# First LayerNorm with spread parameter rows ahead of the transposes, sums in PSUM, reordered mixers

### What does this kernel compute?

```python
h = layer_norm(x, ln_in_g, ln_in_b)
z = h @ w_in                       # 2048 -> 4096: lru_x | lru_g | conf_v | conf_g, 1024 each
a_in  = causal_conv4(lru_x)
a_out = gelu(lru_g) * rg_lru(a_in, ...)      # gates 16 x (64x64), scan over time
b_c   = causal_depthwise_conv31(conf_v * sigmoid(conf_g))
b_out = silu(layer_norm(b_c, conf_ln_g, conf_ln_b))
mix   = concat(a_out, b_out) @ w_out         # 2048 -> 2048
h = layer_norm(ALPHA * h + mix, ln1_g, ln1_b)
h = layer_norm(ALPHA * h + hier_moe(h), ln2_g, ln2_b)   # 32 experts, top-1 group, top-2 experts
```

### What does the change do?

The gain and shift of the first LayerNorm arrive as one row each; TensorE multiplies them by a column of ones into all eight PSUM banks. VectorE applies them to the rows from there, before the transposes. ScalarE rounds each turned bank to the high part and VectorE subtracts from PSUM for the low part. The short series for the decay and the four-tap convolution add up in PSUM. The orders of the mixers' steps and of the output projection's halves are changed.

```diff
+OUT_ORDER = [(0, 1), (1, 1), (0, 0), (1, 0)] + [(n, half) for n in range(2, OUT_CHUNKS) for half in (1, 0)]
+OUT_LAST = [2 * len(IN_ORDER) + OUT_ORDER.index((n, 0)) + 1 for n in range(OUT_CHUNKS)]
+OUT_BANK = (0, 6, 4, 2)
+LRU_BANK = (6, 6, 7, 6)
...
             def load_chunk(i, src):
-                if i >= RAW:
-                    sp.wait_ge(w_lo_ready, 2 * (i - RAW) + 2)
+                before_i = i - RAW
+                if before_i >= len(IN_ORDER):
+                    sp.wait_ge(w_lo_ready, OUT_LAST[before_i - len(IN_ORDER)])
+                elif before_i >= 0:
+                    sp.wait_ge(w_lo_ready, 2 * before_i + 2)
...
-            pool.dma_start(gain0, io["ln_in_g"].partition_broadcast(P)).then_inc(gain_here[0], 16)
-            pool.dma_start(shift0, io["ln_in_b"].partition_broadcast(P)).then_inc(gain_here[0], 16)
...
-            for f in range(0, 4 * TT, 2):
-                pool.wait_ge(hi_act, f // 2 + 1)
-                part = bank_part(f)
-                ins = nc.gpsimd.tensor_tensor(part_lo[part], h_in_t[part], part_hi[part], ALU.subtract)
-            ins.then_inc(h_lo_ready, 1)
...
+            for dst, name, here in ((gain0, "ln_in_g", ln0_here[0]), (shift0, "ln_in_b", ln0_here[1])):
+                act.dma_start(dst, io[name].unsqueeze(0)).then_inc(here, 16)
...
+            for f in range(4 * TT):
+                act.wait_ge(h_turned, f + 1)
+                nc.scalar.copy(part_hi[bank_part(f)], bank_tile(f)).then_inc(hi_act, 1)
...
-            even_banks(h_in_t, h_turned, ht_act, N_G0, N_B0, split=True)
-            upper_w(0)
-            upper_w(1)
+            upper_halves(0, 2)
             act.wait_ge(params_turned, 1)
...
+            conf_square()
+            upper_w(30)
             lru_decays(2)
-            conf_square()
+            conf_deviation()
             lru_root(2)
-            upper_halves(30, 31)
+            upper_w(31)
             lru_gelu(2)
-            conf_deviation()
-            lru_decays(3)
...
             ins.then_inc(conf_done, 1)
+            upper_w(first_out)
+            lru_decays(3)
+            upper_w(first_out + 1)
+            lru_root(3)
+            lru_gelu(3)
...
+            wide_gain = psum[:, 0:4, :].rearrange("p n c -> p (n c)")
+            dve.wait_ge(ln0_spread[0], 1)
             for t in range(TT):
-                standardise(t, t + 1, rows).then_inc(norm_ready, 1)
+                dve.wait_ge(var_ready, t + 1)
+                m = step(V.scalar_tensor_tensor(out=rows[:, t, :], in0=rows[:, t, :], scalar=moments[:, t, 0:1], in1=wide_gain,
+                                                op0=ALU.subtract, op1=ALU.mult))
+            for t in range(TT):
+                dve.wait_ge(root_ready, t + 1)
+                link(V.reciprocal(rstd[:, t:t + 1], rstd[:, t:t + 1]))
+                dve.wait_ge(ln0_spread[1], 1)
+                for c in range(4):
+                    cols = slice(c * 512, (c + 1) * 512)
+                    V.scalar_tensor_tensor(out=rows[:, t, cols], in0=rows[:, t, cols], scalar=rstd[:, t:t + 1], in1=psum[:, 4 + c, :],
+                                           op0=ALU.mult, op1=ALU.add).then_inc(h0_ready, 1)
+            for f in range(4 * TT):
+                dve.wait_ge(hi_act, f + 1)
+                part = bank_part(f)
+                V.tensor_tensor(part_lo[part], bank_tile(f), part_hi[part], ALU.subtract).then_inc(h_lo_ready, 1)
...
-            odd_banks(h_in_t, h_turned, ht_vec, N_G0, N_B0, split=True)
-            dve.wait_ge(hi_vec, 4)
-            for f in range(1, 4 * TT, 2):
-                part = bank_part(f)
-                ins = V.tensor_tensor(part_lo[part], h_in_t[part], part_hi[part], ALU.subtract)
-            ins.then_inc(h_lo_ready, 1)
...
-            for t in range(TT):
-                m = step(V.tensor_tensor(rows[:, t, :], rows[:, t, :], gain0, ALU.mult))
-            dve.wait_ge(vec, m)
-            for t in range(TT):
-                m = step(V.tensor_tensor(rows[:, t, :], rows[:, t, :], shift0, ALU.add))
...
+            series = psum[:, 7, 400:400 + CT]
...
             def lru_conv(i):
-                m = taps([a_in[:, b, c] for c in range(2)], lru_in[:, b], R_LCW, R_LCB, LRU_TAPS - 1, i)
+                partial = [psum[:, LRU_BANK[i], c * SEQ:(c + 1) * SEQ] for c in range(2)]
+                m = taps(partial, lru_in[:, b], R_LCW, R_LCB, LRU_TAPS - 1, i)
...
             lru_drive(0)
+            lru_back(0)
             lru_conv(1)
-            lru_back(0)
             m = conf_conv(3)
...
+            lru_drive(1)
             lru_conv(2)
-            lru_drive(1)
...
             ins.then_inc(conf_normed, 1)
+            lru_back(2)
+            dve.wait_ge(w_used, 2 * len(IN_ORDER))
+            dve.wait_ge(conf_done, 1)
+            split_mix(CT, CT)
             lru_drive(3)
             lru_back(3)
-
-            dve.wait_ge(w_used, 2 * len(IN_ORDER))
             dve.wait_ge(lru_done, PAIRS)
             split_mix(0, CT)
-            dve.wait_ge(conf_done, 1)
-            split_mix(CT, CT)
...
+            for n in range(2):
+                pe.wait_ge(ln0_here[n], 16)
+                for c in range(4):
+                    ins = mm(psum[:, 4 * n + c, :], ones[0:1, :], (gain0, shift0)[n][:, c * 512:(c + 1) * 512], True, True)
+                ins.then_inc(ln0_spread[n], 1)
...
+            for f in range(4 * TT):
+                pe.wait_ge(h0_ready, f + 1)
+                turn_bank(f, f, h_turned)
...
             for i, (q, j) in enumerate(IN_ORDER):
-                project(i)
+                project(i, conf_variance if (q, j) == ("g", 2) else None)
+                if i == 0:
+                    turn_params()
...
                 elif (q, j) == ("x", 3):
+                    conf_mean()
                     lru_gates(2)
-                    pe.wait_ge(conv_ready, 1)
-                    channel_mean(6, conv).then_inc(mean_ready, 1)
...
-            for n in range(OUT_CHUNKS):
+            for j in range(2 * len(IN_ORDER), 2 * (len(IN_ORDER) + OUT_CHUNKS)):
+                n, half = out_chunk(j)
```

More of the change, by code:

```diff
@@ L95, in copies_before @@
     return sum(copies(seat[1]) for seat in SEATS[:x])
-N_G0, N_B0, N_G1, N_B1 = (i * KD for i in range(4))
-ROWS_N = 4 * KD
+N_G1, N_B1 = (i * KD for i in range(2))
+ROWS_N = 2 * KD
 R_LCW = 0
@@ L218, in build @@
         square = square_flat.rearrange("p (c t) -> p c t", c=CT)
-        gain0, shift0 = conv_flat, square_flat
+        gain0, shift0 = conv_flat[0:1, :], square_flat[0:1, :]
         conf_rstd = tmp(SEQ)
@@ L255, in build @@
         norm_here = sem("norm_here")
-        norm_turned = sem("norm_turned")
+        ln0_here = [sem(f"ln0_here{i}") for i in range(2)]
+        ln0_spread = [sem(f"ln0_spread{i}") for i in range(2)]
+        h0_ready = sem("h0_ready")
         norm_p_ready = sem("norm_p_ready")
@@ L366, in chunk_bank, with bank_tile, out_chunk, out_banks @@
             return psum[:, chunk_no(q, i) % 4, :].rearrange("p (a b) -> p a b", a=2)
+        def bank_tile(f):
+            return psum[:, f, :].rearrange("p (k t) -> p k t", k=4)
+        def out_chunk(j):
+            return OUT_ORDER[j - 2 * len(IN_ORDER)]
+        def out_banks(n):
+            return slice(OUT_BANK[n % 4], OUT_BANK[n % 4] + 2)
         def bank_part(f):
@@ L372, in raw_part @@
         def raw_part(j):
-            slot, b = raw_slot[j // 2 % RAW], j % 2
-            return slot[:, :, b * P:(b + 1) * P] if j < 2 * len(IN_ORDER) else slot[:, b * CT:(b + 1) * CT, :]
+            if j < 2 * len(IN_ORDER):
+                return raw_slot[j // 2 % RAW][:, :, j % 2 * P:(j % 2 + 1) * P]
+            n, half = out_chunk(j)
+            return raw_slot[(len(IN_ORDER) + n) % RAW][:, half * CT:(half + 1) * CT, :]
         def split_part(w, j):
@@ L509, in _ @@
                                     base=0, pattern=[[1, P]], channel_multiplier=-1)
+            nc.gpsimd.memset(ones[:, :], 1.0)
             nc.gpsimd.memset(eps[:, :], EPS).then_inc(consts, 1)
@@ L525, in _ @@
             nc.gpsimd.memset(lru_in[:, :, :, 0:LRU_TAPS - 1], 0.0)
-            nc.gpsimd.memset(ones[:, :], 1.0)
             nc.gpsimd.memset(mean_w[:, :], 1.0 / HALF)
@@ L564, in _ @@
             for t in range(TT):
-                pool.wait_ge(norm_ready, TT + t + 1)
+                pool.wait_ge(norm_ready, t + 1)
                 pool.wait_ge(h2_turned, 4 * (t + 1))
@@ L594, in load_rows @@
                 act.dma_start(dst[r:r + n, :], src).then_inc(done, 16)
-            for name, r in (("ln_in_g", N_G0), ("ln_in_b", N_B0), ("ln1_g", N_G1), ("ln1_b", N_B1)):
+            for dst, name, here in ((gain0, "ln_in_g", ln0_here[0]), (shift0, "ln_in_b", ln0_here[1])):
+                act.dma_start(dst, io[name].unsqueeze(0)).then_inc(here, 16)
+            for name, r in (("ln1_g", N_G1), ("ln1_b", N_B1)):
                 load_rows(raw_n, name, r, KD, norm_here)
@@ L612, in upper_w @@
             def upper_w(j):
-                if j % 2 == 0:
```

(163 more changed lines are left out.)

32 lines of the change are left out of this document (3 added, 29 removed).

### Where does the old version spend its time?

How to read it: one execution, slowest core, us unless ns; L and a number is a source line. 1 busy time by engine, 2 the same in 40 slices (tenths; PEclk the granted TensorE clock), 3 DMA queues, 4 the chain that set the end, 5 groups by cost and what they waited for, 6 DMA issues and landing times.

```text
span 1367.0 us, 19755 instructions
## 1 busy us (share of the span) xinstructions
PE 1075.5 (79%) x8444; PEld 643.1 (47%) x8444; DVE 519.5 (38%) x941; ACT 255.1 (19%) x370; POOL 267.5 (20%) x90
## 2 busy tenths in 40 slices
PE   3899977899959986999688865756699968896661
PEld 2899976899833432453242421422245424242220
DVE  7898898720472131103334111222201311222116
ACT  4334546832411100010010100100001001010001
POOL 6588754568620000000000000000000000000002
PEclk8899998999969998999899988888899999998886
DMA  9365543187819999999999999999999999999992
GB/s 276 116 194 183 164 148 123 62 288 275 354 69 383 413 420 421 421 421 420 420 420 421 421 420 421 421 421 420 421 420 421 408 421 421 421 421 420 421 412 85
DMA packets 107459, 465.86 MB, mean 341 GB/s; under 512 B 7015, under 2 KB 56615, under 8 KB 57063
## 3 DMA queue, kind: packets, MB, share of 16 engines
q1 hardware_dynamic: 105840, 459.30, 83.9%
q0 software_dynamic: 960, 5.03, 1.1%
q10 hardware_dynamic: 567, 0.21, 0.1%
HBM read 462.42 MB, written 2.10 MB: 340 GB/s over the span
## 4 chain that ended last, share of the span: by engine, by line
PE 38%; SPq 28%; DMA 16%; DVE 12%; issue 3%; ACT 2%; POOL 1%; DVEq 0%; ACTq 0%
PE psum L1336 37%; SPq L417 18%; SPq L422 9%; DMA ring<-in_exp_w_up 8%; DMA ring<-in_exp_w_down 6%; DVE psum L954 2%; DVE act_lo L905 1%; DMA w_raw<-in_w_out 1%; POOL w_lo L546 1%; DVE region L1197 1%; DVE scratch L949 1%; DVE act_lo L1009 1%; ACT w_hi L620 1%; ACT turned L781 1%; DVE scratch L954 1%
## 5 line engine op out<-in xcount | busy, mean ns | idle before, releaser
L1336 PE MATMUL psum<-ring,turned 128*32 128x256 f32 (+2 forms) x3584 | 364.0, 456 | 109.5 <-DMA ring<-in_exp_w_up 101.8
L1197 DVE TENSOR_TENSOR region<-region,psum 128x512 f32<-128x512 f32 x256 | 160.1, 681 | 541.0 <-PE psum L1336 541.0
L1336 PEld LDWEIGHTS psum<-ring,turned 128*32 128x32 f32 (+2 forms) x3584 | 149.3, 124 | 325.6 <-DMA ring<-in_exp_w_up 159.5
L546 POOL TENSOR_TENSOR w_lo<-w_raw,w_hi 128x2048 fp32r<-128x2048 f32 x48 | 222.7, 4647 | 106.7 <-ACT w_hi L620 106.6
L1336 PE MATMUL psum<-ring,rows 128*32 128x512 f32 (+2 forms) x1024 | 186.9, 698 | 51.5 <-DMA ring<-in_exp_w_down 48.0
L581 POOL TENSOR_TENSOR region<-region,ring 128x1152 f32<-128x1152 f32 x1 | 3.2, 3200 | 950.0 <-ACT region L844 950.0
L1336 PEld LDWEIGHTS psum<-ring,rows 128*32 128x32 f32 (+2 forms) x1024 | 49.2, 129 | 153.3 <-issue 93.8
L620 ACT CAST w_hi<-w_raw 128x2048 fp32r<-128x2048 f32 x48 | 91.1, 1903 | 151.8 <-PE psum L1336 143.2
L1336 PE MATMUL psum<-rows,turned 32*128 32x512 f32 (+2 forms) x512 | 102.1, 670 | 0.8 <-ACT rows L807 0.8
L1336 PEld LDWEIGHTS psum<-turned,scaling 128*128 128x128 f32 x704 | 85.3, 197 | 32.0 <-issue 23.5
L1336 PE MATMUL psum<-turned,scaling 128*128 128x128 f32 x704 | 92.4, 286 | 5.9 <-ACT turned L781 4.7
(11 more groups left out here) (205 smaller groups left out, 742.8 us busy)
## 6 DMA issues: line engine op xcount, KB each, us to landing
ring<-in_exp_w_gate SPq DMA_DIRECT2D x128, 1024.0 KB, 25.0
ring<-in_exp_w_up SPq DMA_DIRECT2D x128, 1024.0 KB, 26.9
ring<-in_exp_w_down SPq DMA_DIRECT2D x128, 1024.0 KB, 26.0
w_raw<-in_w_in SPq DMA_DIRECT2D x16, 2048.0 KB, 8.9
w_raw<-in_w_out SPq DMA_DIRECT2D x8, 2048.0 KB, 8.8
rows<-in_x SPq DMA_DIRECT2D x2, 1024.0 KB, 6.4
scratch<-in_ln_in_g POOLq DMA_DIRECT2D x1, 1024.0 KB, 9.1
scratch<-in_ln_in_b POOLq DMA_DIRECT2D x1, 1024.0 KB, 11.6
```

Of the source, the lines that this page charges most:

```text
L546: nc.gpsimd.tensor_tensor(split_part(w_lo, j), raw_part(j), split_part(w_hi, j), ALU.subtract).then_inc(w_lo_ready, 1)
L1197: V.tensor_tensor(dst, dst, psum[:, bank, :], ALU.add).then_inc(added, 1)
L1336: return nc.tensor.matmul(dst, lhs, rhs, start=first, stop=last)
```

### How long did it take before?

| | |
|---|---|
| median of 3 runs | 1365.31 us (1365.22 to 1369.64) |
| the profiled execution's own time, its span | 1368.74 us, 1367.0 us |
| granted TensorE clock, mean of the span | 0.913 |
| TensorE, VectorE, ScalarE, GpSimd busy | 1075.5, 519.5, 255.1, 267.5 us |
| HBM read over the whole span | 462.42 MB |
| VectorE starts to standardise the rows | at 12.40 us |
| TensorE busy from 85 to 150 us | 65.0 of 65.0 us |
| TensorE busy from 150 to 200, and 200 to 250 us | 42.07 and 40.75 of 50 us |
| DMA share and rate from 400 us to the end | 0.98, 404 GB/s |
| VectorE, one 128x512 product for the fourth long convolution, one operand in PSUM | 0.68 us |

### Did it help?

New time over old: 0.9922, so faster.

The changed kernel takes 1355.88 us (median of 4 runs, 1354.49 to 1356.18), the kernel before in the same comparison 1367.2 us. The ratio is 0.9922, with a 95% interval of 0.9905 to 0.9939: 11.3 us less. The forecast was 1340 us with a range of 1328 to 1353, so the time lies outside it: 11.3 us came of a forecast gain of 25.

What follows compares the result with a forecast made beforehand. TensorE was taken as the bound wherever fed, starved by VectorE, with the experts behind at the DMA stream's rate. Sum: 1365.3 - 11.4 (start) - 14.8 (middle) + 1 (output projection) = 1340 us, range 1328 to 1353.

Steps and rivals of the forecast that it cites:

- The start, 11.4 us forecast: Start of the kernel: VectorE's low-part work ends at 28.4 us, so TensorE stops waiting 11.4 us earlier than 39.82.
- the two wide steps: Start of the kernel: two 2048-wide VectorE steps, estimated at 2.4 us each, 4.8 us of the sum to 28.4 us.
- the row updates of 9 us: Start of the kernel: row updates of 9 us also leave VectorE; no separate gain in the sum.
- The middle, two waits of 14.8 us to go: Middle: TensorE's waits of 5.55 and 9.25 us go, with sums in PSUM and the fourth long convolution freed; 14.8 us gained.
- at a net loss of 1 us: Output projection: hiding the last scan set against the convolution half's split (6.59 us) and the later third weight chunk; 1 us lost.
- the third weight chunk: Output projection: asked for one half later, landing of 15.23 us seen under load; in the worst case TensorE waits all 15.2 us.
- last scan: Output projection: the convolution half starts first and hides this scan; no separate size given.
- The way to the other side: Whole kernel: late parameter rows cost the start's gain and 3 us, middle waits stay, weight chunk waits 15.2 us; 1384 us.
- the boundary term: Boundary to the output projection: its gains and costs set against each other, put at a net loss of 1 us.

### Why was the prediction wrong?

The direction was right, the size was not: 1340 us was forecast, 1355.9 measured, 11.3 us saved in place of 25. The main cause is the reordering that came with the change: it costs 14.3 us (1355.9 us against 1341.5 with all orders put back).

**What the measured gain is.** It is the new start, and the rest of the change nets to nothing. With the new start alone the kernel took 1355.7 us (ratio to before 0.9917), with the whole change 1355.9 (0.9922). TensorE's waits between 160 us and the first recurrent half of the output projection sum to 23.5 us in the kernel before and to 23.1 in the changed one.

How much earlier than in the kernel before two points were reached, from one profile of each kernel:

| | last product of the input projection | start of the second LayerNorm |
|---|---|---|
| new start alone | 12.3 us | 11.2 us |
| new start and sums in PSUM, all orders of before | 28.4 us | 26.4 us |
| the same, with the new order of the output halves | 27.1 us | 21.7 us |
| the whole change | 22.8 us | 13.4 us |

**The start, 11.4 us forecast: right in size, partly by luck.** Alone it measured 12.2 us (1367.9 to 1355.7). VectorE's low-part subtractions ended at 27.4 us, forecast 28.4; the two wide steps, put at 2.4 us each with no row behind it, took 4.54 us together. The second product came at 29.7 us, since TensorE's first product waited for ScalarE's cast. The reason given was half of it. The forecast named the 16.8 us of VectorE beside GpSimd as the wait, and mentioned the row updates of 9 us in passing. When the contention alone was removed from the kernel before, the subtractions fell to 2.5 us, the second product started at 30.5 us, and the kernel took 1368.0 against 1367.5: nothing gained. The row updates, behind a broadcast DMA, held VectorE's series, that held ScalarE, and that held the third weight piece at 52 us. The new start removes both, since the gain and shift are on the rows before the transposes; its third piece starts at 39.8 us.

**The middle, two waits of 14.8 us to go: near in size for the sums, too much for the kernel as changed.** With new start and sums in PSUM, and the orders of before, the kernel took 1341.5 us, 14.2 less than with the start alone. That this is near 14.8 is partly luck: the two waits did not go but fell from 5.4 and 9.3 to 1.1 and 4.7 us, 8.9 in all, and the rest came from a third wait of 2.4 us that vanished, from products that no longer ran at the lower clock (2.17 us behind the shorter wait in place of 3.78), and from about 2 us that were already in hand ahead of these waits. In the changed kernel 5.5 and 3.2 us of waiting remained, and the input projection ended 5.6 us later than with the orders put back. By its trace, its order puts the first pair's scan ahead of the second four-tap sum (9.1 us for that scan with its products, mostly beside GpSimd, from 161.5 us on) and the second pair's drive product ahead of the third one (5.1 us). So between the start and the end of the input projection the changed kernel gained 9.4 us (from 13.4 to 22.8), not 14.8.

**The failed step: at the output projection, the convolution half first and the later weight chunk, "at a net loss of 1 us".** The changed kernel lost 9.4 us between the end of the input projection and the second LayerNorm (from 22.8 to 13.4), with all orders of before 2.0. The term that the forecast feared, TensorE waiting for the third weight chunk, did not come; what came was a wait of 9.5 us for the recurrent half (the half of the output projection that takes the scans' results), whose last scan the forecast took as hidden, and two of 2.3 and 2.2 us for ScalarE's and GpSimd's halves of the weights. It read the order of the output halves and left out the queue of ScalarE, which runs in order. The square and a weight cast now stand ahead of the third pair's decays, and the SiLU and another cast ahead of the fourth's: that pair's sigmoids start at 242.6 us, with the orders put back at 223.8. The last scan then runs beside GpSimd's low halves (5.6 us where it takes 1.3, and the product behind it 4.8 where it takes 0.7), and the recurrent half is ready at 265.2 us, not 238.7. The two convolution halves that TensorE has meanwhile took 13.5 us, about half of that difference. With only the output halves' new order kept the kernel took 1345.6 us: 4.0 us are the halves' order, 10.3 the mixers' orders.

**The range** ended at 1353 because it took the boundary term as small. The way to the other side that the forecast named, late parameter rows, did not happen: TensorE spread them from 2.9 us on and VectorE waited 0.36 us.

**What stays open.** That the orders cost 14.3 us is shown; which single step of them does is read from the traces and not tested apart. Of the mixers' part, the profiles put 4.3 us ahead of the end of the input projection and 4.0 behind it. Two single repairs did not win it back: GpSimd held back during the last scan gave 1352.4 us, with an interval that overlaps the changed kernel's and a second LayerNorm that began no earlier; the third scan and the last decays pulled ahead brought the last decays 10 us forward and gave 1356.0 us, as four recurrent steps then each took about 5 us beside GpSimd. So moving ScalarE's late decays forward is not by itself a cure.

### What carries over to other kernels?

When a change moves the order of several queues, write out for each engine what now stands ahead of the last step of the chain. On an engine that runs in order, a step whose input is ready still waits behind one whose input is late. Test the parts apart before the whole is kept: here start and cheaper sums were worth 26.4 us together, and a reordering made with them took 14.3 back. A wait whose cause is found is not yet a gain, as a second chain may end at the same time: 14 us less of VectorE's time at the start moved nothing by itself, and the start that also took the row updates away gained 12.2.

### What did the runs show of the hardware?

In these traces VectorE's slowdown beside GpSimd depends on where its operands lie, not on its size. With two operands in SBUF two 128x256 scans took 5.6 us beside GpSimd and 1.3 without; seven 128x8 steps of the series took 14.57 us in the kernel before (0.17 us the median one, 4.62 the longest) and 1.42 us with their sum in PSUM. A 128x2048 rounding from SBUF to SBUF, with one input, took 5.6 us beside GpSimd and 1.2 without. The 248 taps with their running sum in PSUM took 0.476 to 0.497 us each in the changed kernel and started about 0.39 us apart, with and without GpSimd at work. By the Trainium skill, "GPSIMD Engine Reference", section 1 (Specifications), GpSimd shares its SBUF interfaces with VectorE, with contention for VectorE instructions with two SBUF inputs or in a two-port mode. The rows with two SBUF inputs, and the taps with one, agree with it. The one-input rounding agrees if it ran in a two-port mode, which no row here names.

The slowed steps did not stretch in proportion to their size: those that met GpSimd early in one of its subtractions took 4.3 to 5.6 us whatever they cost alone, near the 4.6 us of one such subtraction, and those that met it later 1.4 to 3.8. That fits a step being held until GpSimd's instruction ends; no run here tests it by itself.

After waits of TensorE of 5.5 us and more its next product mostly took 3.7 to 3.8 us in place of 2.08. The busy times by stretch (stretch, its length, then each engine's busy time and instructions, the granted clock, DMA share, GB/s) show the clock there, first for the changed kernel, then for the kernel before:

```profile
250.00:275.00 25.00, 15.48 (x107) 15.30 (x107) 17.26 (x7) 7.15 (x7) 14.74 (x5) 0.77 0.59 205
275.00:300.00 25.00, 25.00 (x211) 25.00 (x210) 4.15 (x9) 9.42 (x5) 18.56 (x5) 1.00 0.72 260
```

```profile
250.00:275.00 25.00, 19.14 (x145) 18.92 (x145) 21.70 (x20) 19.93 (x28) 11.20 (x3) 0.86 0.26 85
```

With the mean at 0.77 and 0.86, a part of each stretch ran below the full 2.4 GHz. In the changed kernel the product behind the wait of 9.52 us (266.6 to 270.1 us) had a granted clock of 0.50, which is the lower level of 1.2 GHz; the next 2.8 us had 0.75, and from 275 us on it was 1.00. So this wait cost more than its own length: 1.7 us more in the product behind it (3.75 against 2.08) and 0.6 in the next (2.71).
